# Forget gates of a gated recurrence with features on partitions, their decay as a running product of DVE scans

### What is the reference?

```python
h = rmsnorm(x, norm_mix); f_pre, i = (h @ w_in)[forget columns], (h @ w_in)[value columns]   # 1024 each, 8 heads of 128
f = lb + (1.0 - lb) * sigmoid(f_pre)       # lb from a softmax over hg_lower, one value for each feature
k = 1.0 - f
# chunks of 64 rows, b = cumsum(log f) within the chunk
o = (q * exp(b)) @ S + (q k with decay exp(b_t - b_s), causal) @ v
S = exp(b_last) * S + sum over s of (k_s * exp(b_last - b_s)) v_s
o = rmsnorm of each head(o) * hg_norm * silu(g)
```

### What was edited?

The weights are now the standing operand of the forget blocks and the rows of the window the moving one, so a bank holds 128 features by 512 rows. The factor of the norm then lies along the columns: a matmul with ones spreads the sums of squares over all partitions, and a row of factors is made of them. The host lays out the 448 rows in front backwards, so that the product of all gates behind a row is a running product along the columns, which two scans on DVE take for each feature tile. A key with its decay is (f - 1) times the product ahead, turned to rows by TensorE (32 transposes of 128x128 in all, the last tile with 64 rows) and its sign put right by ScalarE. The own 64 columns are kept as they are, which replaces the eight transposes at L653. The bounds of the gates (hg_lower) come as columns of 128x2x8 in place of 128x2x1024, hg_norm as 8 columns beside the other gains in place of 64 rows of 1024, and the triangle isn't loaded. The steps behind the forget gates move ahead in the plan by 7 steps (one step is 7.8 units of the plan's own count, a unit being a matmul of 512 columns).

```diff
-    at(5, ("round_ones",))
     at(6, ("mean", "win"))
     at(6, ("lower_bound",), act=1)
-    at(7, ("root", "win"))
+    at(7, ("root", "win"), ("spread_root",))
     for c in range(2):
         e = END["f", c]
         at(e, ("forget", c))
-        for t in range(TT + 1):
-            at(behind(e, max(3 * t - 2, 0)), ("forget_log", c, t), act=1)
+        for j in range(TT):
+            at(behind(e, 2 + 2 * j), ("forget_scan", c, j))
+        at(behind(e, 9), ("own_kept", c))
         for t in range(TT):
-            at(behind(e, 17 + 3 * t), ("decay", c, t), pe=-1)
+            at(behind(e, 11 + 2 * t), ("keys_spread", c, t), pe=-1)
...
+    at(behind(e, 50), ("own_logs",))
+    at(behind(e, 51), ("queries",), pe=-1)
+    at(behind(e, 52), ("scan",), act=1)
     for n in range(NL + 1):
-        at(behind(e, 60 + 3 * n), ("level", n), pe=4)
+        at(behind(e, 53 + 3 * n), ("level", n), pe=4)
...
-        log_f = at("log_f", 160, [P, TT, N])
-        log_lo = at("log_lo", 160, [P, TT, N], F32R)
-        log_hi = at("log_hi", 168, [P, TT, N], F32R)
+        forget_f = at("forget_f", 160, [P, TT, WIN])
+        products = at("products", 168, [P, TT, WIN - OWN + 1])
...
-        bound_in = at("bound_in", 184, [P, 2, HEADS * P])
+        rows_mean, rows_log, rows_rstd = [at(name, 184 + 2 * x, [P, WIN]) for x, name in enumerate(("rows_mean", "rows_log", "rows_rstd"))]
...
-        after = at("after", C0 + 0.75, [P, P], F32R)
+        bound_in = at("bound_in", C0 + 0.75, [P, 2, HEADS])
...
-        turn_of = {"oa": (o_nat, oa, None, lower), "m": (gates, m_op, None, slice(0, P)), "x1": (x_own, hx, 1, lower),
+        turn_of = {"oa": (o_nat, oa, 4, lower), "m": (gates, m_op, None, slice(0, P)), "x1": (x_own, hx, 1, lower),
...
-                        sp.dma_start(stage[:, 0], a["after"]).then_inc(S("after_in"), 16)
                         sp.dma_start(bound_in[:, :, :], a["hg_lower"]).then_inc(S("bound_in"), 16)
...
-                        sp.dma_start(hg_rows[lower, :], a["hg_norm"]).then_inc(S("late_in"), 16)
...
-                        pe.wait_ge(S("forget_sig"), TT)
+                        pe.wait_ge(S("forget_scaled"), TT)
                     elif b == ("i", 0):
-                        pe.wait_ge(S("forget_sig"), 2 * TT)
+                        pe.wait_ge(S("forget_scaled"), 2 * TT)
...
+                            if b[0] == "f":
+                                for j in range(TT):
+                                    for x in range(2 - half):
+                                        last = pe.matmul(bank[j], w[:, j * P:(j + 1) * P], hl[:, k, :, x, :], start=p == FIRST[b] and half == 0 and k == 0 and x == 0,
+                                                         stop=p == END[b] and half == 1 and k == k0 + m - 1)
+                                continue
...
+                        pe.matmul(bank[6], ones[:, :].bitcast(F32), sq_sum[:, :], start=True, stop=True).then_inc(S("sums_spread"), 1)
...
-                def own_turned():
-                    pe.wait_ge(S("ob_ready"), 1)
-                    for h in range(HEADS):
-                        last = pe.transpose(bank[6][:, h * OWN:(h + 1) * OWN], keys[upper, LAST, h * P:(h + 1) * P], ident[upper, upper])
-                    last.then_inc(S("forget_t"), 1)
-                def decay(c, t):
-                    pe.wait_ge(S("log_lo"), TT * (c + 1))
+                def keys_spread(c, t):
+                    pe.wait_ge(S("keys_scaled"), TT * (c + 1))
                     u = TT * c + t
                     if u >= 2:
-                        pe.wait_ge(S("decayed"), u - 1)
-                    for j in range(t, TT):
-                        rows = slice(0, OWN) if j == LAST else slice(0, P)
-                        lhs = (after if j == t else ones)[rows, :]
-                        for x, o in enumerate((log_hi, log_lo)):
-                            last = pe.matmul(bank[6 + t % 2], lhs, o[rows, j, :], start=j == t and x == 0, stop=j == LAST and x == 1)
-                    last.then_inc(S("decay_sum"), 1)
+                        pe.wait_ge(S("keys_in_rows"), u - 1)
+                    rows = lower if t == LAST else slice(0, P)
+                    for j in range(TT):
+                        last = pe.transpose(bank[6 + t % 2][rows, j * P:(j + 1) * P], forget_f[:, j, t * P:t * P + rows.stop], ident[:, :])
+                    last.then_inc(S("keys_turned_up"), 1)
...
+                def spread_root():
+                    act.wait_ge(S("rows_mean"), 1)
+                    act.activation(rows_log[:, :], rows_mean[:, :], ACT.Ln).then_inc(S("rows_log"), 1)
+                    act.wait_ge(S("rows_log"), 1)
+                    act.activation(rows_rstd[:, :], rows_log[:, :], ACT.Exp, scale=-0.5).then_inc(S("rows_rough"), 1)
...
                 def forget(c):
-                    act.wait_ge(piece_done, END["f", c] + 1)
-                    act.wait_ge(S("rstd_ready"), 1)
-                    for t in range(TT):
-                        act.activation(keys[:, t, c * N:(c + 1) * N], bank[t], ACT.Sigmoid, scale=rstd_t[t]).then_inc(S("forget_sig"), 1)
-                def forget_log(c, t):
-                    if t == TT:
-                        return
-                    act.wait_ge(S("forget_ready"), TT * c + t + 1)
-                    if c and t == 0:
-                        act.wait_ge(S("decay_sum"), TT)
-                    act.activation(log_f[:, t], keys[:, t, c * N:(c + 1) * N], ACT.Ln).then_inc(S("log_ready"), 1)
-                    act.wait_ge(S("log_ready"), TT * c + t + 1)
-                    act.activation(log_hi[:, t], log_f[:, t], ACT.Copy).then_inc(S("log_hi"), 1)
-                def own_turned():
-                    act.wait_ge(S("forget_t"), 1)
-                    act.wait_ge(S("scan_mask_set"), 1)
-                    act.activation(logf_t[:, :], bank[6], ACT.Ln).then_inc(S("own_logs"), 1)
-                def decay(c, t):
-                    act.wait_ge(S("decay_sum"), TT * c + t + 1)
-                    act.activation(bank[6 + t % 2], bank[6 + t % 2], ACT.Exp).then_inc(S("decay_ready"), 1)
+                    for j in range(TT):
+                        act.wait_ge(S("forget_scaled"), TT * c + j + 1)
+                        act.activation(forget_f[:, j], forget_f[:, j], ACT.Sigmoid).then_inc(S("forget_sig"), 1)
+                def own_logs():
+                    act.wait_ge(S("own_keys"), 2)
+                    act.activation(logf_t[:, :], logf_t[:, :], ACT.Ln).then_inc(S("own_logs"), 1)
+                def keys_spread(c, t):
+                    rows = lower if t == LAST else slice(0, P)
+                    act.wait_ge(S("keys_turned_up"), TT * c + t + 1)
+                    act.activation(keys[rows, t, c * N:(c + 1) * N], bank[6 + t % 2][rows, :], ACT.Copy, scale=-1.0).then_inc(S("keys_in_rows"), 1)
...
+                        dve.tensor_scalar(rows_mean[:, :], bank[6], 1.0 / D, EPS, ALU.mult, ALU.add).then_inc(S("rows_mean"), 1)
...
-                def forget_log(c, t):
-                    if t < TT:
-                        f = keys[:, t, c * N:(c + 1) * N]
-                        dve.wait_ge(S("forget_sig"), TT * c + t + 1)
-                        dve.wait_ge(S("bound_open"), 2)
-                        link(dve.tensor_tensor(f, f, bound_in[:, 1, c * N:(c + 1) * N], ALU.mult))
-                        dve.tensor_tensor(f, f, bound_in[:, 0, c * N:(c + 1) * N], ALU.add).then_inc(S("forget_ready"), 1)
-                    if t:
-                        rows = lower if t - 1 == LAST else slice(0, P)
-                        f = keys[rows, t - 1, c * N:(c + 1) * N]
-                        dve.wait_ge(S("log_hi"), TT * c + t)
-                        dve.tensor_scalar(f, f, -1.0, 1.0, ALU.mult, ALU.add).then_inc(S("keys_ready"), 1)
-                        dve.tensor_tensor(log_lo[:, t - 1], log_f[:, t - 1], log_hi[:, t - 1].bitcast(F32), ALU.subtract).then_inc(S("log_lo"), 1)
-                def own_turned():
-                    dve.wait_ge(S("own_logs"), 1)
-                    dve.tensor_scalar(k_t[:, :], bank[6], -1.0, 1.0, ALU.mult, ALU.add).then_inc(S("own_keys"), 1)
-                def decay(c, t):
-                    u = TT * c + t
-                    rows = lower if t == LAST else slice(0, P)
-                    dve.wait_ge(S("keys_ready"), u + 1)
-                    dve.wait_ge(S("decay_ready"), u + 1)
-                    k = keys[rows, t, c * N:(c + 1) * N]
-                    dve.tensor_tensor(k, bank[6 + t % 2][rows], k, ALU.mult).then_inc(S("decayed"), 1)
+                def spread_root():
+                    v, t, r = rows_mean[:, :], rows_log[:, :], rows_rstd[:, :]
+                    dve.wait_ge(S("rows_rough"), 1)
+                    link(dve.tensor_tensor(t, r, r, ALU.mult))
+                    link(dve.scalar_tensor_tensor(t, t, -0.5, v, ALU.mult, ALU.mult))
+                    dve.scalar_tensor_tensor(r, t, 1.5, r, ALU.add, ALU.mult).then_inc(S("rows_ready"), 1)
```

(107 more changed lines are left out.)

### What did one profiled run look like?

The page is one execution under the profiler, slowest core; times in us unless marked ns, Lnnn a source line. Parts: engine busy times, 40 slices in busy tenths (PEclk is TensorE's granted clock), DMA queues, the critical chain, the costliest instruction groups (busy, mean ns, idle before and its releaser), DMA issues.

```text
span 890.7 us, 10344 instructions; the slowest of 8 cores (885.8 to 890.7 us)
## 1 busy us (share of the span) xinstructions
PE 757.0 (85%) x3408; PEld 383.2 (43%) x3408; DVE 258.1 (29%) x406; ACT 202.0 (23%) x303; POOL 0.2 (0%) x4
## 2 busy tenths in 40 slices
PE   8899999999999999999999999976666666666663
PEld 7766665565666764344557433321111111111110
DVE  4847220635354412326434321211101111000001
ACT  4655221523233211205344211100000000000001
POOL 0000000000000000000000000000000000000000
PEclk9999999999999999888888799999999999999998
DMA  8998878978899999999999999999999999999993
GB/s 255 327 296 293 273 247 275 313 241 248 284 300 334 338 336 333 324 325 334 336 337 329 339 334 341 333 332 338 337 340 334 330 339 337 339 333 335 342 333 98
DMA packets 40483, 278.17 MB, mean 312 GB/s; under 512 B 5169, under 2 KB 5617, under 8 KB 7601
## 3 DMA queue, kind: packets, MB, share of 16 engines
q1 hardware_dynamic: 39632, 274.85, 93.5%
q10 hardware_dynamic: 802, 2.66, 1.0%
HBM read 276.97 MB, written 0.52 MB: 312 GB/s over the span
## 4 chain that ended last, share of the span: by engine, by line
PE 56%; SPq 21%; DMA 17%; ACT 2%; issue 2%; DVE 1%; DVEq 0%; ACTq 0%
PE psum L629 26%; PE psum L617 23%; SPq L529 20%; DMA raw<-in_w_gate 8%; DMA raw<-in_w_up 4%; DMA raw<-in_w_down 4%; DMA x_raw<-in_x_win 2%; PE psum L665 1%; PE psum L675 1%; PE psum L698 1%; ACT high L839 1%; PE psum L762 1%; PE psum L764 1%; PE psum L771 0%; PE psum L747 0%
## 5 line engine op out<-in xcount | busy, mean ns | idle before, releaser
L617 PE MATMUL psum<-raw,hx 128*64 128x512 f32 x736 | 176.3, 609 | 56.2 <-DMA raw<-in_w_up 32.3
L629 PE MATMUL psum<-high,hl 128*128 128x512 f32 x544 | 134.4, 398 | 6.1 <-ACT high L839 5.9
L617 PE MATMUL psum<-raw,act_op 128*64 128x512 f32 x352 | 85.5, 602 | 51.7 <-DMA raw<-in_w_down 51.7
L617 PEld LDWEIGHTS psum<-raw,hx 128*64 128x64 f32 x736 | 51.2, 138 | 167.9 <-issue 167.0
L986 ACT ACTIVATE part<-psum 64x512 f32<-64x512 f32 x57 | 33.8, 592 | 392.0 <-PE psum L617 388.2
L629 PEld LDWEIGHTS psum<-high,hl 128*128 128x128 f32 x544 | 101.5, 190 | 36.7 <-issue 16.2
L617 PE MATMUL psum<-raw,own_op 128*64 128x512 f32 x448 | 102.4, 597 | 0.0
L1080 DVE TENSOR_TENSOR low<-raw,high 128x1024 fp32r<-128x1024 f32 x56 | 68.1, 1224 | 61.7 <-ACT high L839 59.7
L617 PEld LDWEIGHTS psum<-raw,act_op 128*64 128x64 f32 x352 | 25.0, 136 | 111.4 <-issue 111.3
L839 ACT ACTIVATE high<-raw 128x1024 fp32r<-128x1024 f32 x56 | 58.5, 1052 | 61.1 <-PE psum L629 54.1
L629 PE MATMUL psum<-low,hl 128*128 128x512 f32 x272 | 68.5, 390 | 0.3 <-DVE low L1080 0.3
(11 more groups left out here) (213 smaller groups left out, 493.7 us busy)
## 6 DMA issues: line engine op xcount, KB each, us to landing
raw<-in_w_in SPq DMA_DIRECT2D x75, 1024.0 KB, 11.6
raw<-in_w_gate SPq DMA_DIRECT2D x44, 1024.0 KB, 33.6
raw<-in_w_up SPq DMA_DIRECT2D x44, 1024.0 KB, 33.2
raw<-in_w_down SPq DMA_DIRECT2D x44, 1024.0 KB, 34.1
raw<-in_w_out SPq DMA_DIRECT2D x16, 1024.0 KB, 26.8
raw<-in_w_proj_b SPq DMA_DIRECT2D x8, 1024.0 KB, 15.1
raw<-in_w_proj_a SPq DMA_DIRECT2D x8, 1024.0 KB, 12.8
x_raw<-in_x_win SPq DMA_DIRECT2D x8, 512.0 KB, 15.5
```

What stands on the lines that cost most here:

```text
L617: last = pe.matmul(bank[BANK[b]][rows, :], own_operand(b, k), raw[n][:, f], start=k < 2, stop=k >= rows_of(b) - 2)
L629: last = pe.matmul(bank[o], stat_op, w, start=p == FIRST[b] and half == 0 and k == 0 and i == 0, stop=p == END[b] and half == 1 and k == k ...
```

### What were the times without the change?

| | |
|---|---|
| time, median of 3 runs | 898.12 us (893.69 to 902.14) |
| profiled execution, its own time | 892.26 us |
| span of the slowest core in it | 890.7 us |
| TensorE busy | 757.0 us (85%) |
| DVE busy | 258.1 us (29%) |
| ScalarE busy | 202.0 us (23%) |
| DMA | 278.17 MB, mean 312 GB/s |
| chain that ended last, by engine | PE 56%, SPq 21%, DMA 17%, ACT 2%, issue 2%, DVE 1% |
| of it, matmuls of the split blocks (L629) | 26% |
| of it, matmuls of the other blocks (L617) | 23% |
| of it, running sums of the logs (L665) | 1% |

### What was predicted before the run?

It took TensorE to bound the forget-gate stretch and the DMA queue, at 335 GB/s, to set the pace later. Terms of -11.9, +4.0, -0.7 and +0.5 us summed to -8.1 us; forecast 890 us, range 883 to 898 us.

### Faster or slower?

Change in run time: +1.1%.

The changed kernel took 910.25 us (median of 6 runs, 907.06 to 911.12) against 900.5 us for the kernel before on the same chip (893.69 to 902.14, 6 runs): a ratio of 1.0109, 95% interval 1.0076 to 1.0143. It is slower by about 1.1%, where 890 us was forecast. In some executions the cores of a die show a lower clock and the time is up to 6% longer; the ratios leave these out, the medians do not.

What follows compares the result with a forecast made beforehand.

Steps and rivals of the forecast that it cites:

- What bounds the stretch: Forget gates, 134 to 178 us and the next window: TensorE-bound, busy 42.99 of 44 us, then all 45 us.
- The sum of TensorE's work: Forget blocks: running sums go (-11.9 us), transposes come (+4.0), small transposes go (-0.7), one full-precision matmul comes (+0.5): -8.1 us.
- DVE's time should hardly count: Forget-gate stretch: DVE and ScalarE time hardly matters, since TensorE has almost no idle time they could give back.
- The way to the other side: Eight feature tiles: DVE's longer chain delays weight splits' low parts, TensorE waits 1.6 us each, 12.8 us, 903 us; slower by over 1%: 0.06.
- Each microsecond that TensorE wins comes through: Before 267 us: TensorE time saved should start the DMA-bound rest that much earlier.
- The spread constants: Behind the first inputs: 1.3 MB no longer loaded, in a stretch becoming TensorE-bound directly after; counted at nothing.

### Why was the prediction wrong?

The main cause of the slowdown is a stall of TensorE right behind the first forget block. There it waits 4.9 us (in the first profile) for a bank that DVE empties only after three tiles of scans, and 3.5 us for the fourth scan, ahead of the first transposes. It also works at a reduced clock there (0.59 of full speed from 91 to 95 us, 1.00 from 95 us on): 24 matmuls that take 5.66 us at full clock take 7.73. With the scans of that block, the copies behind them and its transposes moved behind other work, and nothing else altered, the kernel took 885.0 us (0.9971 of the kernel before, which takes 887.7 us on that chip) where the change as made took 899.1 us (1.0131) on a chip on which the kernel before takes 887.5 us.

**What bounds the stretch.** The prediction said that TensorE bounds the stretch of the forget gates and that time won there starts the transfer-bound rest earlier. The first half held, and cuts both ways: holding TensorE for 14.2 us in the kernel before made that kernel 17.8 us slower.

**The sum of TensorE's work.** It said -8.1 us, mainly for the running sums that go and the transposes that come. This was nearly right. Its last term, 0.5 us for the added full-precision matmul, was mis-sized: that matmul takes 1.05 us, which makes the sum about -7.5 us. The start of the second sum of the state, late in the window phase, shows what was won. All three lines are of core 3: first the chain of the kernel before with only the sides of the forget matmuls swapped (its time is that of the kernel before, 0.9996), then that of the changed kernel with the scans moved, then that of the change as made.

```profile
333.25 5.12 PE psum L681 x32
```

```profile
326.75 5.12 PE psum L669 x32
```

```profile
339.71 5.12 PE psum L669 x32
```

Without the stall TensorE is there 6.5 us earlier than before, 7.3 us in the mean of the eight cores. Part of the difference arises ahead of all these sums and transposes, where cores of one execution differ by 3 us and more: core 3 starts on the norm's sums of squares at 52.9, 54.3 and 54.6 us in the three. Counted from there the lead is 7.9 us, and the stall costs 12.7 us. Of these, 8.9 us are additional idle time between 67 and 100 us (31.56 us busy without the stall, 22.63 with it, the line below). The slow clock (0.84 against 1.00 there) accounts for 3.4 us more in three places: 6 matmuls take 2.92 us where 12 take 3.07, four transposes 1.09 against 0.63, and 24 matmuls 7.25 against 5.66.

```profile
67.00:100.00 33.00, 22.63 (x88) 16.64 (x85) 17.54 (x30) 9.07 (x13) 0.00 (x0) 0.84 0.51 161
```

**DVE's time should hardly count.** This is the step that failed. It was argued from the kernel before: TensorE had almost no idle time there, so there was nothing for DVE to give back. That says what less DVE work can bring, and nothing of what the same work does in another order. DVE's total hardly changed (259.8 us after, 258.1 before), nor did its work for one tile of a forget block (2.6 us of busy time in five instructions after, besides the scaling of the bank, and 2.5 us in four before, besides the product with the decay). What changed is when it can start, how it is packed and how soon TensorE asks for it. Before, ScalarE read the bank itself with the norm's factor as its scale and DVE's first step began at 61.9 us; no more than one tile's work (2.4 us in a row) stood directly ahead of the addition that empties the bank, which began at 72.8 us. After, a row of factors has to be made first (DVE at it until 63.2 us), then DVE scales four banks, then ScalarE takes the sigmoids, and the first tile begins at 70.9 us as a chain of 2.8 us. Three of them in a row stood ahead of that addition, which began at 79.3 us. And the transposes, which need all four tiles, were planned 11 steps behind the block, where the running sums that they replace stood 17 steps behind (92.1 us in the kernel before); TensorE had reached the transposes at about 85 us and began them at 88.5 us.

**The way to the other side** was named with this mechanism, DVE's chain holding up TensorE, at 12.8 us and a time of 903 us; a slowdown of over 1% was given a chance of 6%. Its size was close, by luck: the stall is worth 14.1 us (899.1 against 885.0), but its form was not eight waits of 1.6 us for low parts but two long ones, for a bank and for the last scan, in one place that could be read from the plan. The two scans of a tile were sized at 1.1 us and take 1.3 us (0.29 and 1.02).

**Each microsecond that TensorE wins comes through.** This failed too. Even without the stall, 6.5 us of TensorE's time made only 2.7 us (887.72 against 885.01). The windows show where the rest stayed: the first pair is the kernel before with sides swapped, the second the changed kernel with scans moved (core 3 of each; the last three columns are granted clock, DMA share and GB/s).

```profile
0.00:260.00 260.00, 253.37 (x1152) 166.79 (x1154) 115.56 (x168) 97.77 (x126) 0.20 (x4) 0.99 0.88 281
260.00:340.00 80.00, 78.95 (x476) 54.15 (x473) 26.04 (x44) 18.30 (x26) 0.00 (x0) 1.00 1.00 333
```

```profile
0.00:260.00 260.00, 251.64 (x1187) 166.49 (x1188) 123.55 (x193) 92.37 (x119) 0.20 (x4) 0.99 0.87 280
260.00:340.00 80.00, 79.94 (x462) 54.20 (x461) 19.48 (x34) 12.35 (x18) 0.00 (x0) 1.00 0.97 319
```

Over all 8 cores the means are 280.5 and 335.1 GB/s in the first, 282.1 and 320.4 in the second. By 340 us that is 99.7 MB against 99.0 MB, and 1.4 MB of constants are no longer among them (278.17 MB in all before, 276.79 after). So the lead in useful bytes is about 0.6 MB, some 2 us at 336 GB/s, against 2.7 us measured. The queue that had been full from 260 us on is no longer always busy there, and a lead on TensorE is not a lead in bytes. That it lacks free slots in this stretch is argued: in both kernels it waits 5.1 us for the sum of the state, which frees some of them.

**The spread constants, 1.3 MB that are no longer loaded, were counted at nothing.** This wasn't tested alone, but by the account above they count: with the 1.4 MB still to be loaded, the 99.0 MB moved by 340 us would have been behind the 99.7 MB of before.

### What carries over to other kernels?

An engine without idle time shows that the others have nothing to give back, not that they can take another order of work: before a change that lengthens a chain on a helper engine, list what the busy engine waits for from it (banks to be emptied, operands) and see what will stand ahead of each in its queue. Where steps are placed by a count of work, look at the placement that comes out, as steps that should be spread can land behind one long piece, and look how soon behind them their result is asked for. And where a stretch ahead of a transfer-bound one is made shorter, count the useful bytes at its end, since only they move the end.

### What did the runs show of the hardware?

A wait of TensorE costs more than its length. In the second measurement of the change as made (899.1 us) TensorE is idle for 3.9 us up to 90.9 us; the windows behind show all 4 us busy at a granted clock of 0.50 of full speed (1.2 of 2.4 GHz), then a mix of both levels at 0.91:

```profile
86.00:91.00 5.00, 1.12 (x6) 0.64 (x5) 3.98 (x7) 1.67 (x2) 0.00 (x0) 0.81 0.57 197
91.00:95.00 4.00, 4.00 (x12) 3.32 (x13) 1.25 (x3) 0.60 (x1) 0.00 (x0) 0.50 0.06 20
95.00:100.00 5.00, 5.00 (x21) 4.05 (x21) 0.00 (x0) 0.56 (x1) 0.00 (x0) 0.91 0.00 0
```

The Trainium skill, page "TensorE: Matmul & The Clock Gate", Part 1, says that "the default state is throttled, and activity releases the throttle"; this trace agrees, by these rows.

The scan is slow for each column. In the changed kernel a scan of 64 columns takes 292 ns and one of 512 columns 1224 ns, 2.08 ns for each further column; a tensor_tensor takes 684 ns for 512 columns and 1223 ns for 1024, 1.05 ns for each. The scan of 384 columns takes 1019 ns, 62 ns more than this line gives. Of the three it alone takes its start value from a tensor; whether that is the reason was not tested.

```profile
L1192 DVE TENSOR_TENSOR_SCAN b_t<-scan_mask,logf_t 128x512 f32<-128x512 f32 x1 | 1.2, 1224 | 6.9 <-ACT q_t L906 6.9
...
L1168 DVE TENSOR_TENSOR_SCAN products<-forget_f,products,ones 128x384 f32<-128x384 f32 x8 | 8.1, 1019 | 0.9
...
L1156 DVE TENSOR_TENSOR forget_f<-psum,rows_rstd 128x512 f32<-128x512 f32 x8 | 5.0, 684 | 12.6 <-PE psum L626 12.5
...
L1167 DVE TENSOR_TENSOR_SCAN products<-forget_f,ones 128x64 f32<-128x64 f32 x8 | 2.3, 292 | 0.8
```

The Trainium skill, page "DVE: opcode table, instruction layouts, handler registers and perf-mode slots", section "Datapath and trigger behaviour", says that the built-in tensor_tensor_scan runs at half throughput; the trace agrees, at a factor of 2.0.

The granted clock fell to 0.81 in stretches between 130 and 325 us in the profile of the first measurement, with TensorE busy throughout, and in none of the five later profiles in that stretch, one of which was of the very same kernel. The first line below is such a stretch; the other two are the kernel before on the slowest core, where it is there later (until 490 us):

```profile
135.00:140.00 5.00, 5.00 (x21) 4.17 (x20) 0.69 (x1) 0.15 (x1) 0.00 (x0) 0.81 0.99 300
```

```profile
356.00:401.00 45.00, 43.87 (x186) 16.72 (x184) 13.68 (x23) 7.39 (x11) 0.00 (x0) 0.83 1.00 324
401.00:445.00 44.00, 44.00 (x174) 22.15 (x171) 23.86 (x41) 20.25 (x39) 0.00 (x0) 0.81 1.00 335
```

The Trainium skill, page "TensorE: Matmul & The Clock Gate", Part 1, tells of a peak-current limiter that takes a whole die to 13/16 of the clock once three of its cores run dense matmuls. The level agrees with the 0.81 here. Its reach agrees only in part: in the kernel before, cores 0 and 1 are at 0.81 from 360 to 440 us and core 2 of the same die at 1.00, and from 130 to 325 us all eight cores of that kernel are at 1.00 with TensorE busy for 194 of 195 us; here the measurement decides. Why the falls came between 130 and 325 us in one profile of the changed kernel and not in the other stays open.
